# Group products moved from GpSimd to VectorE, and the inverse roots to logarithm, exponential and power

**Profile.** One profiled execution on the slowest core, in us unless ns is written; L12 is line 12 of the kernel. 1 busy time (PEld: TensorE's weight loads), 2 busy tenths in 40 slices (PEclk: granted clock), 3 DMA queues, 4 the chain that ended last, 5 costly groups with the idle time before them and its releaser, 6 DMA issues.

```text
span 822.2 us, 15755 instructions; the slowest of 8 cores (812.9 to 822.2 us)
## 1 busy us (share of the span) xinstructions
PE 780.2 (95%) x5290; PEld 414.8 (50%) x5290; DVE 474.3 (58%) x711; ACT 374.8 (46%) x599; POOL 307.3 (37%) x383
## 2 busy tenths in 40 slices
PE   7999799999999999899999999889999999989994
PEld 7656465554444444345554566556444444434442
DVE  0222386863665567754455578786346546766467
ACT  1223375444554574334344577545334346443421
POOL 4101177843001137644110025884300114762294
PEclk9999899999999999899999999999999999999998
DMA  8988747997698662564778975698566674252033
GB/s 121 191 161 148 207 66 117 137 165 148 161 212 192 151 143 36 82 100 66 135 177 178 210 172 129 104 137 145 94 167 162 145 174 128 35 86 38 1 129 128
DMA packets 76606, 108.55 MB, mean 132 GB/s; under 512 B 24112, under 2 KB 45536, under 8 KB 76016
## 3 DMA queue, kind: packets, MB, share of 16 engines
q0 software_dynamic: 29072, 61.33, 44.3%
q1 hardware_dynamic: 47456, 46.20, 21.3%
HBM read 116.78 MB, written 16.78 MB: 162 GB/s over the span
## 4 chain that ended last, share of the span: by engine, by line
PE 65%; issue 9%; DMA 8%; DVE 8%; POOL 4%; ACT 4%; SPq 2%; DVEq 0%; ACTq 0%; POOLq 0%
PE ps L508 39%; PE ps L577 18%; PE ps L524 7%; DMA xT<-xint 3%; DMA ucq<-ub 3%; DMA wrg<-w_in_r 2%; DVE Xn L807 2%; DVE sgc L804 1%; POOL yb L1116 1%; DVE rstd L909 1%; ACT L613 1%; SPq L1264 1%; DMA par<-params 1%; POOL Xn L1116 1%; PE ps L552 1%
## 5 line engine op out<-in xcount | busy, mean ns | idle before, releaser
L508 PE MATMUL ps<-xT,wrg 128*128 128x512 bf16 (+6 forms) x2880 | 536.6, 341 | 22.0 <-DVE sA L807 9.8
L508 PEld LDWEIGHTS ps<-xT,wrg 128*128 128x128 bf16 x2880 | 279.5, 98 | 260.6 <-issue 43.1
L577 PE MATMUL ps<-wo,yb 128*128 128x512 bf16 x768 | 178.7, 379 | 0.0
L1104 POOL DMA_DIRECT2D wrg<-w_in_r x144 | 80.8, 565 | 207.6 <-PE ps L508 192.3
L613 ACT ACT_TABLE_LOAD x72 | 92.4, 1283 | 69.9 <-DVE mv L1032 46.4
L577 PEld LDWEIGHTS ps<-wo,yb 128*128 128x128 bf16 x768 | 74.9, 98 | 86.4 <-issue 0.7
L804 DVE SCALAR_TENSOR_TENSOR Rb<-Rb,ps 128x512 f32<-128x512 f32 (+1 forms) x59 | 40.2, 681 | 73.5 <-PE ps L577 68.7
L804 DVE SCALAR_TENSOR_TENSOR sgc<-uac,par,sgc 128x384 f32<-128x384 f32 (+3 forms) x80 | 67.5, 844 | 25.7 <-ACT sgc L613 21.5
L1116 POOL TENSOR_TENSOR yb<-sA,sgc 128x384 bf16<-128x384 f32 (+3 forms) x40 | 45.1, 1128 | 78.9 <-DVE sA L807 66.7
L524 PE MATMUL ps<-ucq,Lm 128*32 128x384 bf16 (+3 forms) x1280 | 62.4, 349 | 8.1 <-DVE sA L807 5.1
L1116 POOL TENSOR_TENSOR yb<-ucq 128x384 bf16<-128x384 f32 (+3 forms) x40 | 44.0, 1101 | 63.5 <-ACT ucq L613 63.5
(11 more groups left out here) (85 smaller groups left out, 558.2 us busy)
## 6 DMA issues: line engine op xcount, KB each, us to landing
wrg<-w_in_r POOLq DMA_DIRECT2D x144, 256.0 KB, 5.4
ucq<-ub SPq DMA_DIRECT2D x64, 135.0 KB, 3.6
Rb<-xin SPq DMA_DIRECT2D x16, 512.0 KB, 4.4
x1s<-Rb POOLq DMA_DIRECT2D x16, 512.0 KB, 4.1
Rb<-x1s SPq DMA_DIRECT2D x13, 512.0 KB, 4.1
ucq<-ub SPq DMA_DIRECT2D x64, 103.0 KB, 4.7
wo<-w_out_r POOLq DMA_DIRECT2D x24, 256.0 KB, 6.9
out<-Rb POOLq DMA_DIRECT2D x8, 512.0 KB, 4.5
```

What stands on the lines that cost most here:

```text
L508: o = mm(p[:, 0:n], lhsT=wrg[:, k % NSLOT, kk, :], rhs=xT(kk, tok, n), start=(kk == 0), stop=(kk == 7))
L577: o = mm(po[0:n, :], lhsT=yb[:, ec, off:off + n], rhs=wo[:, ec, 512 * h:512 * h + 512], start=(idx == 0), stop=(idx == 11))
L1104: pool.h.dma_start(out=wrg[:, k % NSLOT].rearrange("p k c -> p (k c)"), in_=w_in_d[u // 2, ci]).then_inc(d_w[k % NSLOT], 16)
```

**Starting point.**

| | before |
|---|---|
| time, median of 3 runs | 826.95 us (823.28 to 828.55) |
| time of the profiled execution | 823.72 us, span 822.2 us on its slowest core |
| TensorE (PE) busy | 780.2 us (95%) |
| VectorE (DVE) busy | 474.3 us (58%) |
| ScalarE (ACT) busy | 374.8 us (46%), 92.4 of it in 72 table loads |
| GpSimd (POOL) busy | 307.3 us (37%) |
| GpSimd products of group A / C / B, 40 of each | 1128 / 1101 / 1028 ns each |
| granted TensorE clock, mean of the slowest core | 0.984 |

**Reference program.**

```python
def hybrid_layer(x, ...):                       # applied DEPTH = 2 times; D_MODEL = 1024
    h = einsum("btd,de->bte", x, w_in)          # 1024 -> 4608 columns
    a_bg, a_cg, a_v, a_z, b_v, b_g, b_z, c_u, c_z = split(h)      # 512 channels each
    # group A
    y_a = a_bg * causal_depthwise_conv(a_cg * a_v, conv_a_w, conv_a_b)      # width 3
    y_a = y_a * silu(a_z)
    # group B
    u_b = b_v * sigmoid(b_g)
    u_b = causal_depthwise_conv(u_b, conv_b_w, conv_b_b)                    # width 31
    u_b = silu(layer_norm(u_b, ln_b_g, ln_b_b))                 # over 512 channels
    y_b = u_b * silu(b_z)
    # group C
    p = multiscale_causal_pool(c_u)
    y_c = (einsum("btgc,gcd->btgd", p, pool_w) + pool_b) * pool_scale * silu(c_z)
    out = einsum("bte,ed->btd", concatenate([y_a, y_b, y_c]), w_out)        # 1536 -> 1024
    return layer_norm(DEEPNORM_ALPHA * x + out, ln_g, ln_b)     # over 1024 channels
```

**Change tried.** All products of groups A, B and C (`yA`, `xsub`, `yB`, `yC`) go from GpSimd's order into VectorE's, the LayerNorm ones over two channel groups in one instruction (`h` is the half). The LayerNorm of group B takes its inverse root on ScalarE as the exponential of minus half the logarithm, in place of ScalarE's root and VectorE's reciprocal. The final LayerNorm takes it on GpSimd as a power of variance plus epsilon, in place of ScalarE's root and a small reciprocal on VectorE. GpSimd keeps its DMA issues and the two products by the scale and shift (`fin`) of six of the last unit's chunks. Wait counts follow (two per tile for four).

```diff
-                stages.append((e2 + us(1.2), 1, "sdv", k))
-                for g in range(4):
-                    stages.append((e2 + us(6.0 + 2.3 * g), 1, "xsil", k + (g,)))
+                stages.append((e2 + us(0.9), 1, "rcv", k))
+                for h in range(2):
+                    stages.append((e2 + us(4.9 + 5.4 * h), 1, "xsil", k + (h,)))
...
-                stages.append((e + us(2.2), 1, "sd", s))
...
-                elif stage == "sdv":
+                elif stage == "rcv":
                     n = UNIT_TILES[k[0]][k[1]][1]
                     L = num["s1", k]
                     act.wait_ge(sem["lnv"], L)
-                    run(rstd[:, L % 2, 0:n], rstd[:, L % 2, 0:n], AF.Sqrt, "sdv", bias=eps[:, 0:1])
+                    run(rstd[:, L % 2, 0:n], rstd[:, L % 2, 0:n], AF.Ln, "lnl", bias=eps[:, 0:1])
+                    act.wait_ge(sem["lnl"], L)
+                    run(rstd[:, L % 2, 0:n], rstd[:, L % 2, 0:n], AF.Exp, "rcv", scale=-0.5)
                 elif stage == "xsil":
-                    u, t, g = k
+                    u, t, h = k
                     n = UNIT_TILES[u][t][1]
                     L = num["s1", (u, t)]
-                    act.wait_ge(sem["xmul"], 4 * (L - 1) + g + 1)
-                    run(Xn[:, g % 2, 0:n], Xn[:, g % 2, 0:n], AF.Silu, "xsil", scale=pcol(u // 2, g, 5), bias=pcol(u // 2, g, 6))
+                    act.wait_ge(sem["xmul"], 2 * (L - 1) + h + 1)
+                    for g in (2 * h, 2 * h + 1):
+                        run(Xn[:, g % 2, 0:n], Xn[:, g % 2, 0:n], AF.Silu, "xsil", scale=pcol(u // 2, g, 5), bias=pcol(u // 2, g, 6))
...
-                stages.append((e2 + us(2.0), 1, "rcv", k))
-                for g in range(4):
-                    stages.append((e2 + us(5.4 + 2.3 * g), 1, "xmul", k + (g,)))
+                for h in range(2):
+                    stages.append((e2 + us(2.0 + 5.4 * h), 1, "xsub", k + (h,)))
+                    stages.append((e2 + us(3.6 + 5.4 * h), 1, "xmul", k + (h,)))
+                    stages.append((e2 + us(6.6 + 5.4 * h), 1, "yB", k + (h,)))
...
+                stages.append((end("Ab", k) + us(0.9), 1, "yA", k))
...
+                stages.append((end("pp", k) + us(1.1), 1, "yC", k))
...
-                elif stage == "rcv":
-                    n = UNIT_TILES[k[0]][k[1]][1]
-                    L = num["s1", k]
-                    dve.wait_ge(sem["sdv"], L)
-                    v.reciprocal(out=rstd[:, L % 2, 0:n], in_=rstd[:, L % 2, 0:n]).then_inc(sem["rcv"], 1)
+                elif stage == "xsub":
+                    u, t, h = k
+                    tok, n = UNIT_TILES[u][t]
+                    off, L = tok - BASE[u], num["s1", (u, t)]
+                    dve.wait_ge(sem["yB"], 2 * (L - 1) + h)
+                    dve.wait_ge(sem["stat"], 2 * L)
+                    dve.wait_ge(sem["cbe"], num["cv", (u, 2 * h + 1, t)])
+                    tt_(Xn[:, :, 0:n], cb[:, 2 * h:2 * h + 2, off:off + n], mean[:, L % 2, 0:n].unsqueeze(1).to_broadcast([128, 2, n]), ALU.subtract, "xsub")
                 elif stage == "xmul":
-                    u, t, g = k
+                    u, t, h = k
                     n = UNIT_TILES[u][t][1]
                     L = num["s1", (u, t)]
                     dve.wait_ge(sem["rcv"], L)
-                    dve.wait_ge(sem["xsub"], 4 * (L - 1) + g + 1)
-                    tt_(Xn[:, g % 2, 0:n], Xn[:, g % 2, 0:n], rstd[:, L % 2, 0:n], ALU.mult, "xmul")
+                    dve.wait_ge(sem["xsub"], 2 * (L - 1) + h + 1)
+                    tt_(Xn[:, :, 0:n], Xn[:, :, 0:n], rstd[:, L % 2, 0:n].unsqueeze(1).to_broadcast([128, 2, n]), ALU.mult, "xmul")
+                elif stage == "yB":
+                    u, t, h = k
+                    tok, n = UNIT_TILES[u][t]
+                    off, L = tok - BASE[u], num["s1", (u, t)]
+                    if u > 0:
+                        dve.wait_ge(sem["p2"], total["p2", u - 1])
+                    dve.wait_ge(sem["szs"], num["Bz", (u, 2 * h + 1, t)])
+                    dve.wait_ge(sem["xsil"], 4 * (L - 1) + 2 * h + 2)
+                    tt_(yb[:, 4 + 2 * h:6 + 2 * h, off:off + n], Xn[:, :, 0:n], sz[:, 2 * h:2 * h + 2, off:off + n], ALU.mult, "yB")
+                elif stage == "yA":
+                    u, g, t = k
+                    tok, n = UNIT_TILES[u][t]
+                    off, m = tok - BASE[u], num["Av", k]
+                    if u > 0:
+                        dve.wait_ge(sem["p2"], total["p2", u - 1])
+                    dve.wait_ge(sem["ataps"], 2 * m)
+                    dve.wait_ge(sem["ab"], m)
+                    tt_(yb[:, g, off:off + n], sA[:, m % 2, 0:n], sgc[:, m % 2, 0:n], ALU.mult, "yA")
+                elif stage == "yC":
+                    u, i, t = k
+                    tok, n = UNIT_TILES[u][t]
+                    off, m = tok - BASE[u], num["Cu", k]
+                    if u > 0:
+                        dve.wait_ge(sem["p2"], total["p2", u - 1])
+                    dve.wait_ge(sem["scz"], m)
+                    dve.wait_ge(sem["qpp"], m)
+                    tt_(yb[:, 8 + CG[i], off:off + n], qp[m % 2][:, 0:n], sC[m % 3][:, 0:n], ALU.mult, "yC")
...
+                        dve.wait_ge(sem["agg"], k)
+                        v.tensor_scalar(out=sdt[:, k % 2, 1:2], in0=mv[:, k % 2, 1:2], scalar1=LN_EPS, scalar2=None, op0=ALU.add).then_inc(sem["sd"], 1)
...
-                    dve.wait_ge(sem["sd"], k)
-                    v.reciprocal(out=mv[:, k % 2, 2:3], in_=sdt[:, k % 2, 1:2]).then_inc(sem["rcp"], 1)
...
+            g_.memset(half[:], -0.5).then_inc(sem["half"], 1)
+            pool.wait_ge(sem["half"], 1)
...
-            for k in tiles["Av"]:
-                stages.append((end("Ab", k) + us(1.4), 1, "yA", k))
-            for k in tiles["Cu"]:
-                stages.append((end("pp", k) + us(1.1), 1, "yC", k))
-            for k in tiles["s1"]:
-                e2 = end("s2", k)
-                for g in range(4):
-                    stages.append((e2 + us(4.0 + 2.3 * g), 1, "xsub", k + (g,)))
-                    stages.append((e2 + us(7.6 + 2.3 * g), 1, "yB", k + (g,)))
             for s in range(1, len(CHUNKS)):
                 e1 = end("p2", (s, 1))
                 if s < 25:
                     stages.append((e1 + us(5.6), 1, "store", s))
                 elif s < 31:
                     stages.append((e1 + us(4.6), 1, "fin", s))
+                stages.append((e1 + us(1.9), 0, "pow", s))
             for stage, k in in_order(stages):
                 if stage == "w":
                     load_weight(pool, k)
+                elif stage == "pow":
+                    pool.wait_ge(sem["sd"], k)
+                    tt_(mv[:, k % 2, 2:3], sdt[:, k % 2, 1:2], half[:], ALU.pow, "rcp")
...
-                elif stage == "yA":
-                    u, g, t = k
...
-                elif stage == "xsub":
...
-                    pool.wait_ge(sem["yB"], 4 * (L - 1) + g - 1)
-                    pool.wait_ge(sem["stat"], 2 * L)
-                    pool.wait_ge(sem["cbe"], num["cv", (u, g, t)])
-                    tt_(Xn[:, g % 2, 0:n], cb[:, g, off:off + n], mean[:, L % 2, 0:n], ALU.subtract, "xsub")
...
-                    tt_(yb[:, 4 + g, off:off + n], Xn[:, g % 2, 0:n], sz[:, g, off:off + n], ALU.mult, "yB")
...
-                    tt_(yb[:, 8 + CG[i], off:off + n], qp[m % 2][:, 0:n], sC[m % 3][:, 0:n], ALU.mult, "yC")
```

More of the change, by code:

```diff
@@ L324, in build_nc @@
         eps = sb("epst", [128, 1], F32)
+        half = sb("half", [128, 1], F32)
         bsc = sb("bsc", [128, 2, 4], F32)
@@ L557, in y_ready @@
                 elif ec < 8:
-                    pe.wait_ge(sem["yB"], 4 * (num["s1", (u, t)] - 1) + ec - 3)
+                    pe.wait_ge(sem["yB"], 2 * (num["s1", (u, t)] - 1) + (ec - 4) // 2 + 1)
                 else:
@@ L665, in scalar_program @@
                     if u > 0:
-                        act.wait_ge(sem["yB"], 4 * total["L", u - 1])
+                        act.wait_ge(sem["yB"], 2 * total["L", u - 1])
                     act.wait_ge(sem["Bz"], num["Bz", k])
@@ L673, in scalar_program @@
                     if u > 0:
-                        act.wait_ge(sem["xsub"], 4 * total["L", u - 1])
+                        act.wait_ge(sem["xsub"], 2 * total["L", u - 1])
                     act.wait_ge(sem["d_par"] if u < 2 else sem["d_parb"], 16)
@@ L694, in scalar_program @@
                     po = ps[P.at["s1", k].bank]
-                    act.wait_ge(sem["xsub"], 4 * (L - 2))
+                    act.wait_ge(sem["xsub"], 2 * (L - 2))
                     act.wait_ge(sem["s1"], L)
                     run(mean[:, L % 2, 0:n], po[:, 0:n], AF.Copy, "stat", scale=1.0 / 512)
-                    act.wait_ge(sem["xmul"], 4 * (L - 2))
+                    act.wait_ge(sem["xmul"], 2 * (L - 2))
                     run(rstd[:, L % 2, 0:n], po[:, 0:n], AF.Square, "stat", scale=1.0 / 512)
-                elif stage == "sdv":
+                elif stage == "rcv":
```

(12 more changed lines are left out.)

**Effect.** New time over old: 0.9891, so faster.

The changed kernel takes 816.1 us (median of 4 runs, 814.17 to 816.55) where the kernel before, run beside it, takes 825.1 us (median of 4): a ratio of 0.9891, 95% interval 0.9862 to 0.9920. The profiled execution has a span of 815.0 us on its slowest core.

The account below looks back on a forecast made before the run. TensorE, at 95%, was taken to bound the kernel, with gains only where VectorE holds it up: 827 - 7 (waits) + 5 (tail) = 825, a little less for fewer table loads: 823 us, range 809 to 835.

Parts of the forecast that it names:

- some 25 us at most: Group-A stretches: most that could be won from TensorE's waits of 9.8 and 5.1 us, smaller waits and lower clock.
- VectorE's work would hardly change: VectorE, per unit of two 512-token tiles: 15.2 us taken away, 15.8 us added, no GpSimd hop left.
- 7 us off TensorE's waits: Group-A stretches: TensorE waits 7 us less for VectorE.
- Interference: VectorE's taps: 1007 ns against 684 for an eviction of the same size, while GpSimd runs products.
- The tail, sized at 5 us: Last chunks: the power queues behind the previous chunk's products on GpSimd, adding 5 us at the end.
- a cycle of 6.9 us: Tail, per chunk: products 4.84, ScalarE pass 1.24 and about 0.8 us, where a chunk came every 5.2 us.
- about 8 us of lag: Tail: the longer chunk cycle over five chunks gives 8 us, of which 5 were counted at the end.
- A little less: ScalarE's fewer table loads bring the sum from 825 to 823 us.
- The other side: VectorE waits for exponential and SiLU, evictions 2 us later per half, TensorE loses 12: 839 us; slower by over 1%: 0.20.

**Why the prediction was right, and where its terms were off.**

The time was forecast at 823 us, range 809 to 835, and came out at 816.1. The direction and the range held; two terms of the sum were each less than half of what was measured, with opposite signs. That the sum came so near is in part luck: 11 us too little was counted on the one side and 6 on the other. The 9 us that were won are the difference of two effects: 18 us that TensorE gained because VectorE lost its reciprocals and its entanglement with GpSimd together (its waits for GpSimd's results, and the longer instructions beside GpSimd's products), less 11 us by which the tail (from the last matmul to the end) grew because a power waits in GpSimd's order (and 2 us more or less between runs and cores).

**What bounds the kernel.** The prediction said that only VectorE's lateness in the group-A stretches could give time back, by TensorE's waits and the lower clock beside them, some 25 us at most. That held. TensorE's last matmul ended 18 us earlier on the slowest core of each profile (811.9 to 793.7 us), and the input projections' wait for VectorE's gate product went from 9.8 to 0.3 us. The stretches with output projections took the same time as before, 320 us in all.

**VectorE's work would hardly change.** It was counted as 15.2 us taken away and 15.8 us added per unit; its busy time went from 474.3 to 472.1 us. Right. Products of two groups of 512 were taken at 1.3 us and cost 1.22; taps were taken at 684 ns once GpSimd was quiet and cost 750.

**The mis-sized term: 7 us off TensorE's waits.** On the slowest cores the waits fell by 11 us (31.4 to 20.4), and the clock gave about 7 more (an estimate from the granted clock, 0.92 to 0.97 in three windows before and 1.00 after), for which the sum had no term: 18 us. On the other cores the clock gave less, and the middle core gained 15 us.

The 7 us stood without a working, behind the count that VectorE's work stays equal; what the reciprocals and GpSimd each cost TensorE was not priced. The runs price it. With group B's root as logarithm and exponential alone, products left on GpSimd, the kernel took 0.9950 of the time before. With the move alone, reciprocals left and the old tail, it took 0.9984. With both and the old tail it took 0.9758 (805.3 us), and 0.9801 even when the final LayerNorm's power was taken out altogether. The main cause of the gain is therefore the two together: VectorE's reciprocals (up to 3353 ns each) and its entanglement with GpSimd. In the second and fourth of the four units, with tiles of 512 tokens, their savings add up (4.5 us for the logarithm, 5.4 for the move, 10.6 for both). In the first and third, with tiles of 256 to 384 tokens, neither won anything alone, and the move alone lost 6.6 us in the first; both together won 3.4 us in the third. So the move alone gains nothing in the sum because its gain in two units is lost again in the first. Without the reciprocals VectorE still waited 16.0 us for GpSimd's subtractions and still ran its taps beside GpSimd's products, two of them in 3.91 us instead of 1.60. Without GpSimd the reciprocals stood in front of the products that VectorE had taken over. Why the units differ is not shown.

**Interference.** The prediction took it from the taps being longer than an instruction of the same size that reads PSUM, 1007 against 684 ns. That GpSimd's products cause it is shown: when GpSimd ran 160 products on a tile that nobody else reads, the taps went from 750 back to 1008 ns, and the kernel to 846.6 us. How much of the move's gain is this and how much the waits for GpSimd's results, no run separates.

**The tail, sized at 5 us, cost 11.** The mechanism was forecast as it is: in the final LayerNorm of the last chunks the power sits behind the previous chunk's products in GpSimd's order, and makes a cycle of 6.9 us where 5.2 was possible. The trace has 7.14 us against 5.18, or 9.8 us over five chunks. The mis-sized step is the last one: of about 8 us of lag only 5 were counted. With ScalarE's root put back for the last unit's chunks alone, the tail fell from 21.3 to 10.7 us and the kernel took 805.3 us. Nothing absorbed the lag: the power of the chunk behind the six with products on GpSimd ran at 803.46 us, as the last of these products ended, and VectorE waited for it.

**Table loads.** "A little less" was counted for ScalarE's fewer loads. With ScalarE's root and VectorE's small reciprocal put back for all chunks the kernel took 808.9 us, against 805.3 with the power kept for the chunks before the last unit. So roots, reciprocals and their 48 loads together cost 3.6 us there; what the loads alone cost, and by which wait they reach TensorE, stays open.

**The other side.** The feared 839 us needed TensorE to pay for VectorE's waits on exponential and SiLU. VectorE waits 4.6 us in all for the exponential and 6.8 us for the SiLU passes, and TensorE has no wait for VectorE or ScalarE left in the second unit's group-A stretch.

**What to carry to other kernels.**

Two causes of lateness on one in-order engine need not add up. Here they did in two units and not in the other two, where removing either alone won nothing or lost time. So count what the engine still waits for once one cause is gone before pricing the other, test them as a two-by-two, and look at it stretch by stretch: a change that seems to do nothing can be a gain of 5.4 us in two stretches and a loss of 6.6 in another. A wait of TensorE can also cost more than its length, when the granted clock falls behind it. Before a small instruction goes to an engine that is otherwise idle, look at what else stands in that engine's order in every stretch: here a power of 0.55 us, which did no harm in the first 24 chunks, cost 11 us behind 4.84 us of products whose successor needed it. A product that moves from GpSimd to VectorE also gives back what it cost VectorE in interference, which shows beforehand, at least roughly, as the difference between instructions with two SBUF inputs and those of the same size that read PSUM.

**What was unexpected in the hardware.**

GpSimd's power of a single column took between 547 and 1653 ns, median 1457, over its 32 runs. Right behind GpSimd's products in the tail it took 0.55 us; what makes the others longer is not shown. Interference also hits tiny instructions. One of VectorE's eight copies of two elements per partition took 1.28 us beside GpSimd's products in the kernel with the logarithm alone (their median is 166 ns):

```profile
309.78 1.28 DVE L920 COPY uac<-tailA 128x2 f32<-128x2 f32 x1
...
309.85 1.17 POOL L1112 TENSOR_TENSOR Xn<-cb,mean 128x512 f32<-128x512 bf16 x1
```

In the changed kernel the same copy takes 164 ns on average.
